# One joint gather of an expert's u and v rows in a decoder layer on eight cores

## The edit

On the host `peer_u` and `peer_v` are put side by side in one table `peer_uv`, 16384 rows of 16 KB. For 30 of the 32 choices (4 pairs of 8) one gather fetches both rows of the expert, 128 rows of 16 KB, into two adjacent slots; for the last two choices the table is read as 32768 rows of 8 KB, first u 30 and u 31, then v 30 and v 31, with row numbers 2 e and 2 e + 1 that VectorE writes into `last_rows`. The gates of all four pairs are computed ahead of the dot products. Then everything goes choice by choice: VectorE's dot product, ScalarE's gelu of one column, VectorE's `diag` of 128 x 32 (identity times gelu times gate in one instruction), TensorE's matmuls of this choice. `weight8` is gone. A pair of slots is free after its matmuls. Core of the diff:

```diff
-GATHERED = [(pair, table, j) for pair in range(PAIRS) for table in "uv" for j in range(GATHERS)]
-GATHER_UNIT = {g: WEIGHT_UNITS + n for n, g in enumerate(GATHERED)}
+CHOICES = PAIRS * GATHERS
+SPLIT = CHOICES - 2
+GATHERED = [("uv", n) for n in range(SPLIT)] + [(table, n) for table in "uv" for n in range(SPLIT, CHOICES)]
+GATHER_UNIT, UNITS_ALL = {}, WEIGHT_UNITS
+for _g in GATHERED:
+    GATHER_UNIT[_g] = UNITS_ALL
+    UNITS_ALL += len(_g[0])
+HELD = {u: g for g, first in GATHER_UNIT.items() for u in range(first, first + len(g[0]))}
@@ slots_of_units
+        if u in HELD and len(HELD[u][0]) == 2:
+            taken = min((pair for pair in PAIRED if all(k in freed for k in pair)), key=lambda pair: max(freed[k] for k in pair))
@@ wait_slot_free
-            by_dve = 0 if last < WEIGHT_UNITS else dots_before(last)
-            if last >= WEIGHT_UNITS and GATHERED[last - WEIGHT_UNITS][1] == "u":
-                eng.wait_ge(dotted, by_dve)
+            if last < WEIGHT_UNITS:
+                eng.wait_ge(used, last + 1)
+            elif HELD[last][0] == "u":
+                eng.wait_ge(dotted, HELD[last][1] + 1)
             else:
-                eng.wait_ge(used, last + 1 - by_dve)
+                eng.wait_ge(used, WEIGHT_UNITS + HELD[last][1] + 1)
@@ tensor
-                pe.wait_ge(diag_ready, pair + 1)
                 for j in range(GATHERS):
-                    rows = gather_landed(pe, (pair, "v", j))
+                    pe.wait_ge(diag_ready, GATHERS * pair + j + 1)
+                    rows = gather_landed(pe, "v", GATHERS * pair + j)
@@ scalar
-            for pair in range(PAIRS):
-                act.wait_ge(dotted, GATHERS * (pair + 1))
-                act.activation(gelu8[:, pair, :], dots[:, pair, :], ACT.Gelu_apprx_tanh).then_inc(gelued, 1)
+            for n in range(CHOICES):
+                pair, j = divmod(n, GATHERS)
+                act.wait_ge(dotted, n + 1)
+                act.activation(gelu8[:, pair, j:j + 1], dots[:, pair, j:j + 1], ACT.Gelu_apprx_tanh).then_inc(gelued, 1)
@@ vector, choose
+                    if pair == PAIRS - 1:
+                        for x in range(2):
+                            dve.tensor_scalar(last_rows[rows, x, :], expert_f[rows, slots][:, SPLIT - CHOICES:], 2.0, float(x),
+                                              ALU.mult, ALU.add).then_inc(chosen, 1)
@@ vector, the dot products
-                for j in range(GATHERS):
-                    rows = gather_landed(dve, (pair, "u", j))
-                    dve.tensor_tensor_reduce(rows, rows, x2_rep[:, :], 1.0, 0.0, ALU.mult, ALU.add,
-                                             dots[:, pair, j:j + 1]).then_inc(dotted, 1)
-                dve.wait_ge(gelued, pair + 1)
-                chain.link(dve.tensor_tensor(weight8[:, pair, :], gelu8[:, pair, :], gate8[:, pair, :], ALU.mult))
-                if pair >= 2:
-                    dve.wait_ge(used, WEIGHT_UNITS + GATHERS * (pair - 1))
-                grid = [P, GATHERS, TOK]
-                dve.tensor_tensor(diag[:, pair % 2, :, :], bcast(fold_m[:, :], 1, grid), bcast(weight8[:, pair, :], 2, grid),
-                                  ALU.mult).then_inc(diag_ready, 1)
+            for n in range(CHOICES):
+                pair, j = divmod(n, GATHERS)
+                rows = gather_landed(dve, "u", n)
+                dve.tensor_tensor_reduce(rows, rows, x2_rep[:, :], 1.0, 0.0, ALU.mult, ALU.add,
+                                         dots[:, pair, j:j + 1]).then_inc(dotted, 1)
+                if n >= 2 * GATHERS:
+                    dve.wait_ge(used, WEIGHT_UNITS + n - 2 * GATHERS + 1)
+                dve.wait_ge(gelued, n + 1)
+                dve.tensor_scalar(diag[:, pair % 2, j, :], fold_m[:, :], gelu8[:, pair, j:j + 1], gate8[:, pair, j:j + 1],
+                                  ALU.mult, ALU.mult).then_inc(diag_ready, 1)
@@ gpsimd
+            pairs_of_rows = a["peer_uv"].rearrange("e (x c) -> (e x) c", x=2)
             for gather in GATHERED:
-                if table == "u" and j == 0:
+                if j == 0:
                     pool.wait_ge(chosen, 2 * (pair + 1))
+                if n == SPLIT:
+                    pool.wait_ge(chosen, 2 * PAIRS + 4)
                 wait_slot_free(pool, unit)
+                if n < SPLIT:
+                    to, table, index = wide[SLOT[unit]], a["peer_uv"], experts[:, pair, j:j + 1]
+                else:
+                    x = "uv".index(tables)
+                    to, table, index = place(unit), pairs_of_rows, last_rows[:, x, n - SPLIT:n - SPLIT + 1]
+                pool.indirect_dma_start(to, None, table, bass.IndirectOffsetOnAxis(ap=index, axis=0)
                                         ).then_inc(rows_in[SLOT[unit]], 16)
```

More of the change, by code:

```diff
@@ L144, in slots_of_units @@
     u = 0
-    while u < WEIGHT_UNITS + len(GATHERED):
+    while u < UNITS_ALL:
         for start, group, until in CLOSED:
@@ L325, in layer_kernel @@
         experts = sb("experts", [P, PAIRS, GATHERS], U32)
+        last_rows = sb("last_rows", [P, 2, CHOICES - SPLIT], U32)
         gate8 = sb("gate8", [P, PAIRS, GATHERS])
@@ L328, in layer_kernel @@
         gelu8 = sb("gelu8", [P, PAIRS, GATHERS])
-        weight8 = sb("weight8", [P, PAIRS, GATHERS])
         diag = sb("diag", [P, 2, GATHERS, TOK])
@@ L413, in bcast @@
             return ap.unsqueeze(at).to_broadcast(shape)
-        def dots_before(unit):
-            return sum(g[1] == "u" for g in GATHERED[:unit - WEIGHT_UNITS + 1])
         def place(unit):
@@ L427, in wait_slot_free, with gather_landed @@
                 return
-            by_dve = 0 if last < WEIGHT_UNITS else dots_before(last)
-            if last >= WEIGHT_UNITS and GATHERED[last - WEIGHT_UNITS][1] == "u":
-                eng.wait_ge(dotted, by_dve)
-            else:
-                eng.wait_ge(used, last + 1 - by_dve)
-        def gather_landed(eng, gather):
-            unit = GATHER_UNIT[gather]
-            before = SLOT[WEIGHT_UNITS:unit].count(SLOT[unit])
-            eng.wait_ge(rows_in[SLOT[unit]], 16 * (before + 1))
-            return place(unit)
+            if last < WEIGHT_UNITS:
+                eng.wait_ge(used, last + 1)
+            elif HELD[last][0] == "u":
+                eng.wait_ge(dotted, HELD[last][1] + 1)
+            else:
+                eng.wait_ge(used, WEIGHT_UNITS + HELD[last][1] + 1)
+        def gather_landed(eng, table, n):
+            first = GATHER_UNIT["uv" if n < SPLIT else table, n]
+            slot = SLOT[first]
+            eng.wait_ge(rows_in[slot], 16 * sum(SLOT[u] == slot for u in GATHER_UNIT.values() if u <= first))
+            return slots[slot + (n < SPLIT and table == "v")]
         bias_loads = [(rel[0:BUCKETS, :], a["rel_bias"]), (rel[BUCKETS:BUCKETS + 1, :], a["c_neg"]), (hot[:, :], a["c_hot"])]
@@ L1333, in _ @@
                 pool.dma_start(dst, src).then_inc(late_in, 16)
+            pairs_of_rows = a["peer_uv"].rearrange("e (x c) -> (e x) c", x=2)
             for gather in GATHERED:
-                pair, table, j = gather
+                tables, n = gather
+                pair, j = divmod(n, GATHERS)
                 unit = GATHER_UNIT[gather]
-                if table == "u" and j == 0:
+                if j == 0:
                     pool.wait_ge(chosen, 2 * (pair + 1))
+                if n == SPLIT:
+                    pool.wait_ge(chosen, 2 * PAIRS + 4)
                 wait_slot_free(pool, unit)
-                pool.indirect_dma_start(place(unit), None, a["peer_" + table],
-                                        bass.IndirectOffsetOnAxis(ap=experts[:, pair, j:j + 1], axis=0)
+                if n < SPLIT:
[4 more added lines that the diff above has]
+                pool.indirect_dma_start(to, None, table, bass.IndirectOffsetOnAxis(ap=index, axis=0)
                                         ).then_inc(rows_in[SLOT[unit]], 16)
@@ L1398, in shared_arrays @@
         "rel_bias": i["rel_bias"], "kv_norm": i["mla_kv_norm"][0].reshape(1, KV_RANK), "w2": w2, "pe_t": pe, "ln_t": ln,
-        "keys_t": i["peer_sub_keys"][0].transpose(2, 0, 1), "peer_u": i["peer_u"][0], "peer_v": i["peer_v"][0],
+        "keys_t": i["peer_sub_keys"][0].transpose(2, 0, 1), "peer_uv": np.concatenate([i["peer_u"][0], i["peer_v"][0]], 1),
         "ln_ffn": np.stack([i[f"ln_ffn_{w}"][0].reshape(GRP, 512) for w in "gb"], 1),
```

## The program it belongs to

```python
def peer_ffn(x, w_query, sub_keys, expert_u, expert_v):     # N = 256 tokens, D = 2048
    q = (xt @ w_query).reshape(N, 8, 2, 128)                # 8 heads, two halves
    s1, s2 = q[:, :, 0] . sub_keys[0], q[:, :, 1] . sub_keys[1]   # 128 keys each
    v1, i1 = top_k(s1, 16); v2, i2 = top_k(s2, 16)
    top_s, flat = top_k(v1[..., :, None] + v2[..., None, :], 16)
    experts = e1 * 128 + e2                                 # 16 of 16384 per head
    gate = softmax(top_s)
    act = gelu(einsum('chkd,cd->chk', expert_u[e_c], x_c))
    return einsum('chk,chkd->cd', gate * act, expert_v[e_c])
```

## The kernel as it stood

| what | us |
|---|---|
| median of 3 runs (lowest, highest) | 807.68 (807.16 to 808.68) |
| the profiled execution's own time | 806.66 |
| its span, slowest of 8 cores (all: 802.9 to 804.9) | 804.9 |

### Its profile

One profiled execution on the slowest core, in us unless ns is written; L12 is line 12 of the kernel. 1 busy time (PEld: TensorE's weight loads), 2 busy tenths in 40 slices (PEclk: granted clock), 3 DMA queues, 4 the chain that ended last, 5 costly groups with the idle time before them and its releaser, 6 DMA issues.

```text
span 804.9 us, 7333 instructions; the slowest of 8 cores (802.9 to 804.9 us)
## 1 busy us (share of the span) xinstructions
PE 520.5 (65%) x3160; PEld 236.5 (29%) x3160; DVE 201.2 (25%) x471; ACT 56.9 (7%) x138; POOL 88.3 (11%) x80
## 2 busy tenths in 40 slices
PE   1999999789786764679778464586844132406134
PEld 1876753333342321247422011132322000000000
DVE  0101000221231110100000001044559854170531
ACT  0000000210321100000000000011212000000000
POOL 1010000001000000000000000000051777223000
PEclk9999999899998887899969766698857575555555
DMA  8999999999999999999999999999999999999993
GB/s 267 334 331 323 336 345 343 342 340 342 324 350 335 347 341 347 342 344 341 343 340 346 342 344 338 346 341 344 340 333 329 341 346 338 341 333 342 344 338 116
DMA packets 26208, 267.64 MB, mean 333 GB/s; under 512 B 3622, under 2 KB 4107, under 8 KB 4672
## 3 DMA queue, kind: packets, MB, share of 16 engines
q1 hardware_dynamic: 15984, 199.15, 72.6%
q0 software_dynamic: 9616, 67.85, 24.8%
q10 hardware_dynamic: 576, 0.18, 0.1%
HBM read 266.88 MB, written 0.28 MB: 332 GB/s over the span
## 4 chain that ended last, share of the span: by engine, by line
DMA 50%; PE 35%; DVE 10%; ACT 2%; issue 1%; another core or an unknown queue 1%; POOL 0%; SPq 0%; POOLq 0%; DVEq 0%; ACTq 0%
DMA t_ring<-stream 19%; DMA t_ring<-peer_v,t_experts 17%; DMA t_ring_x<-stream 14%; PE big L563 9%; PE big L576 9%; PE acc L528 8%; PE big L701 2%; PE big L865 1%; DVE t_ring L1290 1%; PE acc L550 1%; PE fold L517 1%; PE big L624 1%; PE att L595 1%; ACT t_probs L901 1%
## 5 line engine op out<-in xcount | busy, mean ns | idle before, releaser
L865 PE MATMUL big<-t_ring,t_diag 128*32 128x512 f32 x160 | 35.3, 986 | 118.0 <-DVE t_diag L1298 79.6
L528 PE MATMUL acc<-t_ring,t_x_own 128*32 128x512 f32 x424 | 60.8, 665 | 26.6 <-DMA t_ring<-stream 26.6
L1340 POOL DMA_INDIRECT t_ring<-peer_u,t_experts x20 | 29.1, 1457 | 429.9 <-DVE t_experts L1272 397.9
L1022 DVE STREAM_TRANSPOSE t_partial<-acc 128x512 f32<-128x512 f32 (+1 forms) x37 | 25.9, 699 | 198.3 <-PE acc L528 177.7
L1290 DVE CUSTOM_DVE_ANT_0 t_ring<-t_ring,t_x_rep 128x2048 f32<-128x2048 f32 x20 | 45.7, 2291 | 66.4 <-DMA t_ring<-peer_u,t_experts 66.4
L563 PE MATMUL big<-t_x_all,t_ring 128*128 128x256 f32 x224 | 52.7, 396 | 0.0
L865 PEld LDWEIGHTS big<-t_ring,t_diag 128*32 128x32 f32 x160 | 4.6, 137 | 147.0 <-DVE t_diag L1298 82.3
L563 PEld LDWEIGHTS big<-t_x_all,t_ring 128*128 128x128 f32 x224 | 43.8, 198 | 9.8 <-issue 3.7
L576 PE MATMUL big<-t_ring,t_x_all 128*128 128x512 f32 x96 | 42.8, 599 | 0.0
L528 PE MATMUL acc<-t_ring,t_y_sum 128*32 128x512 f32 x96 | 19.5, 949 | 20.3 <-DMA t_ring<-stream 20.3
L528 PE MATMUL acc<-t_ring,t_o_mla 128*32 128x512 f32 x104 | 18.1, 825 | 12.4 <-DMA t_ring<-stream 12.4
(11 more groups left out here) (289 smaller groups left out, 579.5 us busy)
## 6 DMA issues: line engine op xcount, KB each, us to landing
t_ring<-stream SPq DMA_DIRECT2D x67, 2048.0 KB, 33.0
t_ring_x<-stream SPq DMA_DIRECT2D x9, 2048.0 KB, 34.0
t_ring_mem<-stream SPq DMA_DIRECT2D x7, 2048.0 KB, 31.1
t_ring_out<-stream SPq DMA_DIRECT2D x6, 1024.0 KB, 40.9
t_ring<-stream SPq DMA_DIRECT2D x5, 1024.0 KB, 22.1
t_ring_mid<-stream SPq DMA_DIRECT2D x4, 1024.0 KB, 29.0
t_ring_flat<-stream SPq DMA_DIRECT2D x4, 1024.0 KB, 31.6
t_x_all<-x_all SPq DMA_DIRECT2D x1, 2048.0 KB, 10.7
```

What stands on the lines that cost most here:

```text
L528: mm = pe.matmul(acc[lit(name) % 2][j * TOK:(j + 1) * TOK, :], tokens[:, GRP * m + j, :], w[:, j * 512:(j + 1) * 512], start=m == 0, stop= ...
L865: mm = pe.matmul(big[1][q * TOK:(q + 1) * TOK, :], diag[:, pair % 2, j, :], rows[:, q * 512:(q + 1) * 512], start=pair + j == 0, stop=pair ...
L1022: dve.transpose(partial[:, n % 2, 0:cols], acc[n % 2][:, 0:cols]).then_inc(acc_taken[n % 2], 1)
L1340: pool.indirect_dma_start(place(unit), None, a["peer_" + table], bass.IndirectOffsetOnAxis(ap=experts[:, pair, j:j + 1], axis=0)).then_inc ...
```

## Forecast, written ahead of the run

The prediction took the full DMA queue as the bound. From a span of 804.9 us it took 0.8 for gaps, 0 for bytes, handover, loop and end, giving 804.1, or 806.9 as median; range 803.8 to 810.2.

## Measured

| | before | after |
|---|---|---|
| median of 12 runs each, same chip, us | 807.67 | 805.42 |
| profiled execution: own time, span of the slowest core | 806.66, 804.9 | 805.06, 802.6 |
| profiled execution: median span of each die | 803.8, 803.9 | 800.4, 800.7 |

What follows compares the result with a forecast made beforehand.

Steps and rivals of the forecast that it cites:

- The bound: Whole kernel: the DMA engines set the time, pumping 267.64 MB at some 341 GB/s, with about 9.5 us after the last landing.
- the bytes: Gathers: 67.1 MB before and after, so nothing saved or added, 0 us.
- the end: After the last landing: a 1 MB v still lands last, the same 7.6 us follow its matmuls, drain unchanged, 0 us.
- rival D: Gathers and final drain: coarser pieces widen the drain or serve worse, 810 us; chance 0.09.
- The serial loop: Choice-by-choice loop: 13 us more VectorE time, in a stretch where it is about half busy, costs 0 us.
- The rate: Gather stretch: fewer gaps between pieces save 0.8 us, between 0 and 2.0; at worst 1.2 us slower.
- Rival B: Gather stretch: gaps between pieces vanish altogether or the laggard engine catches up, 805.7 or 803.8 us; chance 0.27.
- B's own sign: Gather stretch: a rate of 343 GB/s and more would show the faster rival.
- The handover: From weight stream to gathers: gather 8 arrives between 629.3 and 635.5 us, delay hidden by 7.4 MB of reserve, cost 0.
- the 637 at which the first engine was to run dry: Between stream and gathers: the first DMA engine runs dry at about 637 us unless gather 8 is there.
- signs of being right: Gathers at 340 to 342 GB/s, share 0.99 to 1.00; first dot 622 to 629; 9.5 us after last landing.
- Rival C: Between stream and gathers: reserve runs dry, 810.7 to 820 us, shown by share under 0.98 from 630 to 660; chance 0.09.

Runs made afterwards that it cites:

- e3: Kernel after, with the last two choices also fetched as joint gathers, no split; ratio 0.9995 to the kernel before, die span +0.9 us.
- e4: Kernel before, its 64 gathers in the old order, with only gelu and diag done choice by choice; ratio 1.0007, die span +0.2 us.
- e9: Kernel before, with each double unit of the weight stream issued as two transfers of 8 KB pieces; ratio 0.9988, die span +2.6 us.
- e10: Kernel after, with each joint gather issued as two of 8 KB rows, repeated on another chip; ratio 1.004 to the kernel before, die span +0.9 us.
- e11: Kernel after, unchanged, rerun on a third chip; ratio 0.9956 to the kernel before, die span -3.0 us.
- a_after: Kernel after, unchanged, rerun on a second chip; ratio 0.9987 to the kernel before, die span -2.9 us.
- e5: Kernel after, each joint gather issued as two of neighbouring 8 KB rows of the joint table; ratio 1.0015 to the kernel before, die span +0.9 us.
- e1: Kernel after, each joint gather issued as two of 8 KB rows from the old tables; ratio 0.9988 to the kernel before, die span +0.1 us.
- e2: Kernel after, with only the first 6 choices fetched by two 8 KB-row gathers each; ratio 0.9955 to the kernel before, die span -1.3 us.
- e7: Kernel after, with gather 8 waiting for the matmuls of three choices instead of one; ratio 1.001 to the kernel before, die span -1.1 us.
- e6: Kernel after, first 6 choices as two 8 KB-row gathers each, gates of pairs 1 to 3 back in the loop; ratio 0.9994, die span -1.3 us.
- e8: Kernel after, each joint gather issued as two of 64 partitions with 16 KB rows; ratio 1.1236 to the kernel before, die span +60.8 us.

## Review

### Why the prediction came out as it did

**The bound, the bytes, the end: as predicted.** The kernel is a pump of the same 267.6 MB, the span ends 9.5 us after the last landing and the last matmuls wait for that landing. e3 shows what the split of the last two choices is worth there: 12.5 against 9.5 us of tail. The drain did not widen: 5.1 us from the mean engine's end to the last landing (793.09 - 788.0), as before (795.39 - 790.3), so rival D fell.

**The serial loop: as predicted, 0.** e4 measures +0.2. `diag` took 0.30 us where 0.25 was taken.

**The rate: the step that failed.** It took 0.8 us with ends of 0 and 2.0; measured are 2.8 by the rates and 2.9 to 3.0 by the die span. The step compared busy engine-us per MB of the stream (46.9) with that of the gathers (47.1) and called the two row sizes equal but for 0.8 us. That compares two kinds of traffic. What it needed was the same traffic at the other size. By the pages of all eight cores (share x 16 x span / MB, the mean):

| engine-us per MB | stream | gathers |
|---|---|---|
| before | 46.8 (16 KB) | 47.1 (8 KB) |
| after, same chip | 46.9 (16 KB) | 46.4 (16 KB) |
| e9 | 47.3 (8 KB) | 47.2 (8 KB) |
| e10, same chip as e9 | 47.0 (16 KB) | 47.1 (8 KB) |
| e11, same chip as e9 | 47.0 (16 KB) | 46.6 (16 KB) |

At the same size the gathers are cheaper than the stream, so the step saw less than half of what the size is worth. (The second chip, of a_after and e5, has 47.0 for 16 KB gathers and 47.5 for 8 KB ones: chips differ by as much as sizes.) Then it bounded the gain by the idle share, 0.01 of 197 us. The share didn't move (0.99 before, after and in e1), and the rate moved at the same share: what a smaller piece costs lies inside the time that counts as busy. e1 and e10 take the 16 KB pieces away and keep all else, and lose the whole gain; e9 takes them from the stream and loses 2.6 us against the kernel before. Rival B had the time (805.7 to 803.8) with the wrong mechanism: the gaps that the share shows did not go, and e2 has the higher rate without a dry spell in which a laggard could catch up. That the time fell into B's bounds is luck. B's own sign, a rate of 343 and more, did come.

The Trainium skill (Perfetto Trace Analysis, the section DMA Optimizations) says that larger transfers saturate memory better and speaks of steps up to 8 KB; here the step from 8 to 16 KB still gives 1.5% for the gathers (e10 against e11) and 0.6% for the stream (e9 against e11).

**The handover: it came out later than taken, the cost still near 0.** Its terms: the stream's last unit came 6.2 us later on core 6, the upper end of the 0 to 6.2 taken, and by the first dot products some 3.8 us later on the mean of eight cores (6.9 less 3.1 of added work). From it to the first dot 19.25 us passed on core 2, against 16.1 before plus 2.8 taken. From the first dot to gather 8 out 8.65 us passed, where 6.9 were taken; 1.05 of the difference is GpSimd, 2.95 us beside VectorE's dot instead of 1.9. So gather 8 was out at 637.6 on core 6 and 639.45 on core 2, the slowest, and not between 629.3 and 635.5; past the 637 at which the first engine was to run dry, and on cores 1 and 2 it did most: 0.93 and 0.91. Two signs of being right missed: the first dot on core 2 (630.8, not 622 to 629) and the rate. Rival C's sign, a share clearly under 0.98 from 630 to 660 us, came on core 2 alone (0.96; the others 0.98 to 1.00). Its price was wrong. C took the time for which engines stand dry as time added at the end; e7 has 5.3 us of idle time on the mean of its cores and pays 1.8 us by the die span against a_after (1.4 to 3.0), and e2 and e6, which have no dip, are no faster. That turns between the two queues go by piece fits e2: with half the piece the first dot comes 4.2 us earlier.

The Trainium skill (DMA: Bandwidth & Descriptors, the section on queues and rings) has an engine change queues at packet boundaries; the 4.2 us between e2 and the kernel after agree with that, if a row's piece is what it drains before it changes.

**What stays open.** Why a 16 KB piece costs less per byte. Fewer DMAs and longer pieces were changed together in e1, e9 and the change itself, and e8, meant to part them, could not. So "16 KB pieces" stands for both wherever this text names them as the cause. What sets 342 GB/s at a full share, when core 1 of e7 moves 395, is open too.

### What to carry to other kernels

When a kernel is bound by a full DMA queue, read GB/s over a long stretch on all cores, not the busy share: a share of 1.00 doesn't say that the pieces are as cheap as they can be, and a step from 8 to 16 KB can still be worth over a per cent, as it was for these gathers. Compare on one chip, since chips differed by as much as the effect, and look at all cores, not at the slowest of each run: two different cores made a delay of 6 us look like 8. Price a change of piece size with the same traffic at the other size, by one run on the kernel as it is, rather than with another queue that happens to use that size. A short dry spell in the middle cost less than its length here (e7), while a microsecond behind the last landing costs a whole one (e3).

### What the runs showed of the hardware

- Pieces of 16 KB against 8 KB with the queue full, GB/s per core: 343 to 344 against 338 to 340 for random rows (e11, e10), 340 to 342 against 338 to 339 for the stream (e11, e9), on one chip. On another chip 16 KB rows ran at 339 to 342 (a_after) and 8 KB rows at 333 to 336 (e5).
- A core moved 395 GB/s at a share of 1.00 while five others stood partly dry (e7, core 1), against 339 to 346 on all cores from 690 to 780 us, when none was dry.
- Gathers of 64 partitions, two at a time, ran at 223 to 359 GB/s by core from 660 to 780 us, where those of 128 ran at 343 to 346 in the kernel after, all engines busy in both.
- GpSimd's issue of one indirect DMA took 0.94 us alone, 1.90 to 2.24 us where VectorE ran its 128 x 2048 dot products back to back in the kernel before, and 2.47 to 2.96 us there in the kernel after.
- After a dry spell of 2 to 11 us (e7) all eight cores moved 321 to 327 GB/s for 30 us at a share of 0.99, and then 339 to 346 again.
